# Hybrid encoder block in float32 on eight cores: the two late row loads issued eight weight pieces later in the one load queue

### What does this kernel compute?

```
h  = rms_norm(x, norm_mix_w)
qa, ka, va, z, xbc, dt, qs, ks, vs, gate_logits = split(h @ w_in)       # w_in: 1024 x 7952
oa = windowed attention(qa, ka, va);  ob = SSD mixer(z, xbc, dt);  oc = stick-breaking attention(qs, ks, vs)
merged = g0 * (oa @ wo_a) + g1 * (ob @ wo_b) + g2 * (oc @ wo_c)
x  = x + merged @ w_merge                                               # 1024 x 1024
h  = rms_norm(x, norm_ffn_w)
x  = x + square(relu(h @ w_ff1)) @ w_ff2                                # 1024 x 4096, 4096 x 1024
out = rms_norm(x, final_norm_w)
```

### What was edited?

The block with the wait for `y_product` 4 and the four row loads stands behind piece 50 instead of behind piece 42. Nothing else is changed: the same loads, slots, waits and readers.

```
-FINAL_ROWS_AFTER = TILES[tile_of("merge")][2][3]
+FINAL_ROWS_AFTER = TILES[tile_of("ff1", 1)][2][3]
```

### What did one profiled run look like?

One profiled execution on the slowest core, in us unless ns is written; L12 is line 12 of the kernel. 1 busy time (PEld: TensorE's weight loads), 2 busy tenths in 40 slices (PEclk: granted clock), 3 DMA queues, 4 the chain that ended last, 5 costly groups with the idle time before them and its releaser, 6 DMA issues.

```text
span 314.6 us, 3562 instructions; the slowest of 8 cores (310.7 to 314.6 us)
## 1 busy us (share of the span) xinstructions
PE 281.4 (89%) x1439; PEld 164.0 (52%) x1439; DVE 122.1 (39%) x218; ACT 83.8 (27%) x119; POOL 18.6 (6%) x48
## 2 busy tenths in 40 slices
PE   0599999999999999999999999699999899878682
PEld 0478744766577675586788883365332233222110
DVE  1796262245545724368677647511101000000002
ACT  2463540163756446331414211000000100000001
POOL 1001283000101100000000000000000000000000
PEclk9999999999999999999999999988888888868887
DMA  6999919998999479999992400299999999999971
GB/s 132 318 362 326 336 48 282 306 326 308 289 282 259 154 226 265 300 329 346 339 328 86 133 0 2 67 316 344 335 348 344 346 334 350 354 334 324 309 234 33
DMA packets 13104, 82.25 MB, mean 261 GB/s; under 512 B 1528, under 2 KB 2336, under 8 KB 3744
## 3 DMA queue, kind: packets, MB, share of 16 engines
q1 hardware_dynamic: 13008, 81.89, 80.7%
q10 hardware_dynamic: 80, 0.13, 0.1%
HBM read 81.75 MB, written 0.27 MB: 261 GB/s over the span
## 4 chain that ended last, share of the span: by engine, by line
PE 54%; issue 35%; DVE 3%; DMA 3%; ACT 2%; POOL 1%; SPq 0%; POOLq 0%; ACTq 0%
PE pj L1137 25%; PE pj L1125 11%; PE pj L1202 6%; DMA raw<-weights 3%; PE pj L1150 2%; PE mx L1337 1%; PE mx L1270 1%; PE mx L1278 1%; PE mx L1346 1%; PE mx L1283 1%; DVE xsT L794 1%; PE mx L1296 1%; PE mx L1222 1%; PE mx L1328 1%; POOL stat L596 1%
## 5 line engine op out<-in xcount | busy, mean ns | idle before, releaser
L1137 PE MATMUL pj<-hH,w_hi 128*128 128x512 f32 x112 | 45.2, 404 | 0.0
L1137 PE MATMUL pj<-hH,w_lo 128*128 128x512 f32 x112 | 43.8, 391 | 0.0
L1137 PE MATMUL pj<-hL,w_hi 128*128 128x512 f32 x112 | 43.7, 390 | 0.0
L1125 PE MATMUL mx<-raw,fT 128*64 128x512 f32 x128 | 36.3, 706 | 5.7 <-DMA raw<-weights 4.2
L1125 PE MATMUL pj<-raw,h2T 128*64 128x512 f32 x128 | 36.3, 725 | 3.2 <-DMA raw<-weights 2.6
L1125 PE MATMUL pj<-raw,hown 128*64 128x512 f32 x160 | 36.5, 598 | 0.0
L815 DVE TENSOR_TENSOR w_lo<-raw,w_hi 128x1024 fp32r<-128x1024 f32 x22 | 26.3, 1233 | 11.2 <-ACT w_hi L657 11.2
L794 DVE SCALAR_TENSOR_TENSOR xsT<-tok,cols,xsT 128x509 f32<-128x509 f32 (+2 forms) x30 | 22.5, 750 | 10.2 <-ACT xsT L643 9.5
L1137 PEld LDWEIGHTS pj<-hH,w_hi 128*128 128x128 f32 x112 | 21.0, 188 | 7.6 <-issue 3.6
L1125 PEld LDWEIGHTS pj<-raw,h2T 128*64 128x64 f32 x128 | 10.7, 159 | 26.9 <-issue 24.6
L1125 PEld LDWEIGHTS mx<-raw,fT 128*64 128x64 f32 x128 | 9.6, 154 | 28.7 <-issue 20.6
(11 more groups left out here) (250 smaller groups left out, 310.2 us busy)
## 6 DMA issues: line engine op xcount, KB each, us to landing
raw<-weights SPq DMA_DIRECT2D x73, 1024.0 KB, 18.4
xin<-x_window SPq DMA_DIRECT2D x4, 512.0 KB, 10.8
raw<-weights SPq DMA_DIRECT2D x4, 512.0 KB, 10.2
trev<-rel_rows SPq DMA_DIRECT2D x2, 128.0 KB, 13.0
x_own<-x_own SPq DMA_DIRECT2D x2, 128.0 KB, 3.2
wrow<-final_norm_w SPq DMA_DIRECT2D x2, 128.0 KB, 4.7
wdt<-w_dt SPq DMA_DIRECT2D x1, 128.0 KB, 18.6
out<-yout SPq DMA_DIRECT2D x1, 128.0 KB, 2.4
```

The costliest lines, as they stand in the source:

```text
L1125: m = pe.matmul(dst[OWN * h:OWN * h + OWN, 0:cols.stop - cols.start], tokens(k), w, start=begins, stop=ends)
L1137: m = pe.matmul(dst, w[:, kk, cols], h[:, kk, :], start=kk == 0 and x == 0, stop=kk == KT - 1 and x == 2)
```

### How long did it take before?

| what | value |
|---|---|
| median of the runs | 316.32 us (315.7 to 316.9) |
| the profiled execution, its own time | 316.31 us |
| span of its slowest core (1), first to last instruction | 314.6 us |
| spans of the eight cores | 310.7 to 314.6 us |
| mean granted TensorE clock: cores 0 and 1 / the other six | 0.93 / 0.98 to 1.00 |
| TensorE busy / weight loads busy | 89% / 52% of the span |
| read from main memory | 81.75 MB, 261 GB/s over the span |

### Did it help?

New time over old: 0.948, so faster.

The changed kernel takes 299.97 us (median of four runs, 298.94 to 304.67) against 316.07 for the kernel before; the ratio of the two is 0.948 with a 95% interval of 0.945 to 0.951. The forecast was 297.5 us in a range of 294.5 to 307.

The account below looks back on a forecast made before the run. The DMA stream of pieces 43 to 74, held by the row loads' wait, was taken as the bound. Landing 287.3 plus last piece 1.94, tail 6.65 and 1.7 gave 297.6, said as 297.5 us; range 294.5 to 307.

Parts of the forecast that it names:

- What bounded the kernel: DMA stream of pieces 43 to 74 sets the end; it starts when the row loads' 23.0 us wait ends.
- Pieces 43 to 50: Weight pieces issue earlier: 43 at 175.2, 44 and 45 at 185.5, 46 to 49 at 188.3, 50 by 198.2.
- The new end of the stream: Pieces at 3.15 us from 185.5 land at 287.3 against 305.6 on core 1, 18.3 us earlier; core 2 at 286.3.
- Slots: Each piece's slot is free before its turn in the stream; tightest is piece 54, at 210.4, with 10 us spare.
- Rows later: Row loads land at 211 us behind pieces 44 to 50; `x_own` reader starts at 219.9, slack 9 us, no cost.
- More traffic beside the mixer's last part: DMA traffic beside the work between 185 and 203 us slows it by 0; bounds 0 and 0.2 us.
- The tail: Behind the last matmuls 6.65 us stay unchanged, and the execution takes 1.7 us more than the span.
- The first wait: TensorE's waits begin 15 to 20 us later than 246 at clock 1.00; at 0.81 none in last 30 us.
- TensorE at 0.81: Rival: TensorE at a granted clock of 0.81, not the stream, sets the end; 305.4 us; chance 0.30.
- the two cases: Clock 1.00 in the last 100 us, forecast 297.5 us, chance 0.57; or TensorE at 0.81, 305.4 us, 0.30.
- Half a gain: Rival: holes in the stream eat half of the 18.3 us gain; 302 to 310 us; chance 0.09.
- Rows too late: Rival: `x_own` lands after 219.9 and delays TensorE before ff1, one us per us; 317.7 at 0.81; slower, chance 0.02.

Follow-up runs that it names:

- the two kernels without the wait: Changed kernel with row loads waiting for `cb_product` 1, not `y_product` 4: rows behind piece 42, 300.78 us (0.9443); behind piece 50, 302.46 us (0.9502).
- behind 58: Changed kernel with the row-load block moved from behind piece 50 to behind piece 58: 314.5 us in one execution, ratio 0.996.
- the first group: Runs on one chip varying the wait, order and number of pieces; the changed kernel again took 302.16 us against 318.54 before, ratio 0.9488.

### Why the prediction came out as it did

**What bounded the kernel**: right for the kernel before. Without the wait the gain is there wherever the rows stand, and on core 2 the stream's last landing moved by 16.1 us, as the time did. That every core of the kernel before waits in front of its last piece, whatever its clock, fits.

**Pieces 43 to 50**: right in each start: 175.1 (175.2), 185.44 (185.5), 188.2 (188.3), 193.6 (between 190.6 and 198.2).

**The new end of the stream**: the direction and place were right, the size was off. On core 2 the last piece landed at 288.58, the forecast for it was 286.3. Two terms of the sum were too small. The row loads' price was taken to be inside the 104.95 us of before; there they had fallen in the restart of the stream, where the engines were not full anyway, and now they stand in its middle, where they cost about the 1.7 us by which the two kernels without the wait differ (1.5 by their bytes). And the stream does not have its full rate from its first piece on: 265 GB/s in 190 to 195, with the DMA share at 0.99. It is there too without the rows (293 GB/s in that stretch). Against 342 GB/s, those 5 us lack 0.39 MB, 1.1 us. Both together are 2.8 us, about the 2.3 missing; this split is an estimate. Why the engines are slow at that place was not tried.

**Slots**: right. No hole in the DMA share behind 190, where the tightest piece, 54, was issued at 210.2 (210.4 forecast).

**Rows later**: right for this change, with a landing at 213 to 214 instead of 211 and the reader at 218.2 without a wait. The slack was 4 to 5 us, not 9: half of the difference is the later landing, the rest that the forecast took the reader's start, 219.9, from core 1 at its lower clock, and core 2 starts it at 218.2. Eight places later it costs all (behind 58).

**More traffic beside the mixer's last part**: taken as 0. The first half-product of ua starts at 194.9 after as at 195.1 before in the same core's timeline; nothing is seen.

**The tail**: 297.2 - (288.58 + 1.94) = 6.7 us, and 1.7 around the span; both as taken. The sum with the measured landing: 288.58 + 1.94 + 6.68 + 1.74 = 298.94.

**The first wait**: core 2's waits for pieces begin at 268.06, 21 us later than 246.75, where 15 to 20 were forecast. And on core 0, at 0.81 too in its last pieces (2.33 us for 8 matmuls), TensorE still waits for pieces at 279.36 and 285.4, where at 0.81 there should have been no wait in the last 30 us.

**Rivals**: TensorE at 0.81 was priced at 305.4 us. One of the four executions of the changed kernel took 304.67, with cores 2 and 3 at a mean clock of 0.934 and spans of 302.8 and 303.0 (303.7 forecast); the others didn't. In the profiled execution core 1 had 0.81 only from 251 us on, where the 297.0 of the forecast counts on it from 215 on, and its matmuls ended at 286.7. The prediction called 0.81 a mean between two levels; the rows don't show that: core 1 of the kernel before has 0.81 in each single microsecond from 240 to 250. Its "twelve pieces at 2.1" add up to 25.2 and not 25.7; at the 2.14 that the rows give (12.83 us for six) the 297.0 stands. The Trainium skill, page "TensorE: Matmul & The Clock Gate", section "Seeing it yourself", has the whole die held at 13/16 of the clock once three of its cores run dense matmuls. The traces agree in its size, 0.81, but not in its reach: it came late or not at all, and mostly in cores two by two. Which of the two cases would come was not worked out by the prediction, only weighed (0.57 against 0.30); that the median fell on the first is the likelier draw. Half a gain: no. Rows too late: the mechanism is real, its place is 4 to 8 pieces further on.

So the error of 2.5 us in the time is the stream's 2.3 us on core 2, less the 1.0 that was added, by luck in the right direction, by taking core 1's later stream, and some 1 us by which the other executions lay above the profiled one.

### What carries over to other kernels?

Here a wait in a queue of loads was paid by everything behind it: read the queue's own waits, and where a load needs a place that becomes free late, look first for a place that is free early; moving the load back is the second best, since it then takes its bytes out of the full stream. When a stream sets the end, a filled hole is worth its length and no more: here the first four pieces past the wait brought 11.5 of 16.4 us. Once it is filled, look how near the next bound is; here it was TensorE at its lower clock. Before moving a load further back, work out its landing from the bytes queued in front of it: here the slack of 4 to 5 us was used up four pieces later, and the whole gain eight pieces later.

### What was not expected of the hardware?

The lower granted clock came in pairs of cores: 0 and 1 (0.93) in the profile of the kernel before, 2 and 3 in one execution after, 2 to 5 in the profile without the last eight loads. On the chip of the first group it was different: there all eight cores had mean clocks of 0.94 to 0.97. With the matmuls of ff1 and ff2 halved and every core waiting for pieces, the clock in most of these stretches fell to 0.50, which is 1.2 GHz; core 2:

```profile
245.00:250.00 5.00, 4.01 (x14) 1.05 (x10) 0.00 (x0) 0.00 (x0) 0.00 (x0) 0.50 0.97 352
```

and half of a piece's matmuls then took what all of them take at 1.00:

```profile
288.77 1.98 PE L1126 MATMUL mx<-raw,fT 128*64 128x512 f32 x4 [0.39 <-DMA raw<-weights]
```

1.98 us for 4 against 1.94 us for 8. So leaving out work on an engine that waits for data did not make its last step shorter, and that kernel's end is the stream's with a last piece of the same length.
